# Encoder block on eight cores: every feed-forward pass with seven products for eight, memory products moved into the attention, PSUM banks split 4, 2 and 2

**Profile.** One profiled execution on the slowest core, in us unless ns is written; L12 is line 12 of the kernel. 1 busy time (PEld: TensorE's weight loads), 2 busy tenths in 40 slices (PEclk: granted clock), 3 DMA queues, 4 the chain that ended last, 5 costly groups with the idle time before them and its releaser, 6 DMA issues.

```text
span 3568.3 us, 46754 instructions; the slowest of 8 cores (3552.9 to 3568.3 us)
## 1 busy us (share of the span) xinstructions
PE 3336.3 (93%) x16504; PEld 1645.2 (46%) x16814; DVE 1949.3 (55%) x2998; ACT 730.9 (20%) x1319; POOL 357.7 (10%) x671
## 2 busy tenths in 40 slices
PE   6999898989979999999999999998897999999995
PEld 2444343434455445445445465664343444444442
DVE  5566667675673222222222635557757675766747
ACT  3111110202541001001011224333332112111122
POOL 0110101000101011011111000000100011110111
PEclk8999999999999999999999999999898999999998
DMA  5553536444857578478478443231424355464547
GB/s 138 83 96 69 93 63 98 73 76 80 195 108 127 84 115 141 75 119 143 73 118 138 78 94 63 51 69 37 97 66 82 65 95 95 74 105 72 87 77 173
DMA packets 146099, 337.62 MB, mean 95 GB/s; under 512 B 31312, under 2 KB 45904, under 8 KB 145360
## 3 DMA queue, kind: packets, MB, share of 16 engines
q0 software_dynamic: 96432, 283.88, 48.5%
q1 hardware_dynamic: 49440, 50.72, 4.9%
HBM read 589.02 MB, written 20.97 MB: 171 GB/s over the span
## 4 chain that ended last, share of the span: by engine, by line
PE 80%; DVE 10%; DMA 5%; issue 4%; ACT 1%; DVEq 0%; SPq 0%; ACTq 0%; POOL 0%; another core or an unknown queue 0%; POOLq 0%
PE ps L967 24%; PE ps L827 17%; PE ps L911 10%; PE ps L851 8%; PE ps L877 4%; PE ps L1107 4%; PE ps L762 3%; PE ps L835 3%; DMA wfm<-w1gu 2%; PE ps L1183 2%; DMA scr_t<-pf 1%; DVE XA L1557 1%; PE ps L1126 1%; PE ps L804 1%; PE ps L813 1%
## 5 line engine op out<-in xcount | busy, mean ns | idle before, releaser
L827 PE MATMUL ps<-XB,wfm 128*128 128x512 bf16 x2869 | 646.0, 381 | 22.9 <-DVE sg L1807 18.6
L827 PEld LDWEIGHTS ps<-XB,wfm 128*128 128x128 bf16 x2944 | 289.3, 98 | 359.5 <-issue 27.3
L1308 ACT COPY sgf<-ps 128x512 f32<-128x512 f32 x264 | 152.9, 586 | 882.5 <-PE ps L967 869.2
L967 PE MATMUL ps<-XA,wfm 128*128 128x512 bf16 x1380 | 314.1, 382 | 15.6 <-DVE HB L2106 7.7
L1751 DVE TENSOR_TENSOR sgf<-ps,sgf 128x512 f32<-128x512 f32 x264 | 180.0, 689 | 265.8 <-ACT sgf L1308 212.8
L851 PE MATMUL ps<-actb,wd 128*128 128x512 bf16 x1380 | 303.1, 379 | 1.5
L1618 DVE SCALAR_TENSOR_TENSOR HB<-ps,HB 128x1024 f32<-128x1024 f32 x224 | 270.9, 1222 | 50.5 <-PE ps L911 48.7
L967 PEld LDWEIGHTS ps<-XA,wfm 128*128 128x128 bf16 x1408 | 138.0, 98 | 186.4 <-issue 23.7
L851 PEld LDWEIGHTS ps<-actb,wd 128*128 128x128 bf16 x1408 | 137.8, 98 | 165.9
L2141 POOL DMA_DIRECT2D wfm<-w1gu x176 | 94.2, 535 | 1092.1 <-PE ps L827 368.7
L1355 ACT ACTIVATE sg<-sg 128x512 f32<-128x512 f32 x88 | 55.5, 631 | 708.8 <-DVE sg L1807 708.8
(11 more groups left out here) (241 smaller groups left out, 4507.5 us busy)
## 6 DMA issues: line engine op xcount, KB each, us to landing
wfm<-w1gu POOLq DMA_DIRECT2D x176, 512.0 KB, 7.6
wfm<-w2gu POOLq DMA_DIRECT2D x88, 512.0 KB, 6.7
wdq<-w2q POOLq DMA_DIRECT2D x104, 256.0 KB, 7.5
wdq<-w1q POOLq DMA_DIRECT2D x88, 256.0 KB, 8.4
wd<-w1d POOLq DMA_DIRECT2D x64, 352.0 KB, 4.4
wfm<-winqk POOLq DMA_DIRECT2D x32, 512.0 KB, 5.3
HB<-xT_oth SPq DMA_DIRECT2D x32, 256.0 KB, 11.6
HB<-xT_own SPq DMA_DIRECT2D x32, 256.0 KB, 13.6
```

The source lines that it names most:

```text
L827: ins = nc.tensor.matmul(ps[:], wt[:, k, :], XN[name][:, k, hs(hf)], start=k == 0, stop=k == KC - 1)
L967: ins = nc.tensor.matmul(ps[:], wt[:, at, :], rhs, start=i in (1, 2, 5) and k == 0, stop=k == 7, skip_group_check=True)
L1308: nc.scalar.copy(out=slot(i, part, q)[:], in_=PS[bank_of['a', p, part, q]][:]).then_inc(act_done.h, act_done.up(('snap', p, i, part, q)))
```

**Old kernel.**

| what | value |
|---|---|
| measured times, three runs | 3566.45, 3567.55 and 3762.48 us, median 3567.55 |
| span of the profiled execution | 3568.3 us (the cores: 3552.9 to 3568.3) |
| PE busy | 3336.3 us, 93% |
| VectorE busy | 1949.3 us, 55% |
| ScalarE busy | 730.9 us, 20% |
| GpSimd busy | 357.7 us, 10% |
| chain that ended last | PE 80%, DVE 10%, DMA 5%, issue 4%, ACT 1% |
| stages, from the chain of waits | pass 0 to 946 us, pass 1 to 2060, mixer and cross attention to about 2707, pass 2 to the end |

**Task.**

```python
D_MODEL, D_FF, MEM_LEN = 2048, 5632, 256
DILATED_PAIRS = ((128, 1), (512, 4), (2048, 16))      # 12 rotary heads of 128

def swiglu(x, w_gate, w_up, w_down):
    return (jax.nn.silu(x @ w_gate) * (x @ w_up)) @ w_down

def memory_cross_attention(u, m, w_cq, w_ck, w_cv, w_co):     # 4 heads of 512
    q, k, v = u @ w_cq, m @ w_ck, m @ w_cv            # reshaped into heads
    s = jnp.einsum('bshc,bmhc->bhsm', q, k) * (512 ** -0.5)
    o = jnp.einsum('bhsm,bmhc->bshc', softmax(s), v)
    return o @ w_co

    h = x
    h = h + 0.5 * swiglu(rmsnorm(h, g1), w1_gate, w1_up, w1_down)
    h = h + hybrid_mixer(rmsnorm(h, g2), positions, w_in, pool_w, pool_scale, w_out)
    h = h + memory_cross_attention(rmsnorm(h, g3), rmsnorm(mem, g4), w_cq, w_ck, w_cv, w_co)
    h = h + 0.5 * swiglu(rmsnorm(h, g5), w2_gate, w2_up, w2_down)
    return rmsnorm(h, g6)
```

**Patch.** All three passes use the block form with seven products for eight in the groups of pairs 2 to 17, and pass 1 gets the same group sizes as the others. In every pass the first group (four slices) is computed plainly, from tokens that are not yet normalised; VectorE multiplies the norm in behind, and normalises the tokens meanwhile. The token sums and first weight sums for the second group stand between the first group's down products. The memory products run in the attention, through the ring `A` of PSUM banks, which has four banks where it had three; the ring `V` has two where it had three. ScalarE writes the tokens times their gain for some of the norms. The rotary angles are computed in packed form, in four chunks in pass 0 and four in pass 1, three steps to a pair. The square sums of pass 0 are added on VectorE and not on TensorE. Moves of buffers that follow from this are left out of the diff below.

```diff
-G = 11
-NWD = 5
...
-def groups(p):
-
-    if p == 1:
-        return [(i * G, G) for i in range(NF // G)]
+def groups():
+
     return [(2 * sum(PAIRS[:i]), 2 * n) for i, n in enumerate(PAIRS)]
...
+def open_units(p):
+
+    if p == 1:
+        return [(part, f, hf) for f in range(4) for part in ('gate', 'up') for hf in range(2)]
+    return [(part, f, hf) for f0 in (0, 2) for hf in range(2) for f in (f0, f0 + 1) for part in ('gate', 'up')]
+
+
+def norm_steps(hf):
+    return [('stat', hf), ('root', hf), ('inv', hf)]
 
 
 def scales(hf, ks):
     return [('scale', hf, k) for k in ks]
 
 
-def squares(hf, ks):
-    return [('sq', hf, k) for k in ks]
-
-
-def block_sums():
+def open_steps(p):
+
+    units = open_units(p)
+    plain = [('g',) + u for u in units]
+    post = [('post',) + u for u in units]
+    if p == 0:
+        yield from [('in', 0, k) for k in range(KC)]
+        yield plain[0]
+        yield from norm_steps(0)
+        yield from scales(0, range(4))
+        for i in range(4):
+            yield plain[1 + i]
+            yield from [('in', 1, 4 * i + k) for k in range(2)]
+            yield post[i]
+            yield from [('in', 1, 4 * i + 2 + k) for k in range(2)]
+        yield from norm_steps(1)
+        held = scales(0, range(4, KC)) + scales(1, range(KC))
+        yield from weave([st for i in range(5, 16) for st in (plain[i], post[i - 1])] + [post[15]], held)
+    elif p == 1:
+        yield from plain[:3]
+        yield from norm_steps(0)
+        yield plain[3]
+        yield from norm_steps(1)
+        held = scales(0, range(KC)) + scales(1, range(KC))
+        yield from weave([st for i in range(4, 16) for st in (post[i - 4], plain[i])] + post[12:], held)
+    else:
+        yield from plain[:2]
+        yield from norm_steps(1)
+        held = scales(1, range(KC))
+        yield from weave([st for i in range(2, 16) for st in (post[i - 2], plain[i])] + post[14:], held)
+
+
+def first_sums():
 
     steps = []
     for n in range(4):
-        steps += scales(1, (2 * n, 2 * n + 1)) + scales(1, (8 + 2 * n, 9 + 2 * n)) + [('t', 1, n), ('t', 2, n)]
+        steps += [('t', 1, n), ('t', 2, n)]
+    steps += sums(2, 1)
+    steps += [('t', 3, n) for n in range(4)] + sums(2, 2) + [('t', 4, n) for n in range(4)]
     return steps
 
 
...
     for n in range(q, last):
         steps = opening(n)
-        if n > 2 and n == q and seven(gi - 1):
+        if n == q and seven(gi - 1):
             steps.append(('sum', 1, 'gate', n))
         if n > 2:
-            steps.append(('sum', 2, 'gate', n))
-        steps += [('sum', 1, 'up', n), ('sum', 2, 'up', n)] + (sums(n, 3, 4) if n < 2 else sums(n, 3))
+            steps += [('sum', 2, 'gate', n), ('sum', 1, 'up', n), ('sum', 2, 'up', n)]
+        steps += sums(n, 3)
         if seven(gi) and n > q:
             steps += acts(n - 1, 1, 2, 3, 4)
         steps += second(n) + others(n, seven(gi) and n == last - 1)
-        if p == 0 and n - 4 in range(16):
-            steps = list(weave(steps, [('ang', n - 4, i) for i in range(12)]))
+        if p < 2 and n - 4 in range(16):
+            steps = list(weave(steps, [('ang', p, (n - 4) // 4, 3 * ((n - 4) % 4) + i) for i in range(3)]))
         yield from steps
...
+MEMORY = [(kind, hh, u) for kinds in (('ck', 'cq'), ('cv', 'co')) for hh in range(4) for kind in kinds for u in range(4)]
+MEMORY_SHARE = (0, 7, 7, 7, 7, 3, 2, 2, 7, 7, 6, 5)
...
+            n = MEMORY_SHARE[3 * j + g]
+            yield from weave(list(weave(bulk, memory[:n])), held)
+            memory = memory[n:]
             held = att_steps(j, g)
-    yield from weave([('wop', i) for i in range(3)], held)
+    yield from weave(memory + [('wop', i) for i in range(3)], held)
     for i in range(4):
...
-        rings = {'A': [0, 1, 2], 'S': [3, 4], 'V': [5, 6, 7], 'F': list(range(8)), 'X': list(range(6)), 'P': []}
+        rings = {'A': [0, 1, 2, 7], 'S': [3, 4], 'V': [5, 6], 'F': list(range(8)), 'X': list(range(6)), 'P': []}
...
-                pe.wait_ge(dve_done, dve_done.at(('mn', KC - 1)))
-                project((kind, hh, u), 'F', wt, KC, lambda k: MN[:, k, :], 256)
+                pe.wait_ge(mn_in, 16)
+                project((kind, hh, u), 'A', wt, KC, lambda k: MNB[:, k, :], 256)
...
+            def plain(part, f, hf):
+
+                m = base + 2 * f + (part == 'up')
+                pe.wait_ge(w_in[m % NWFM], 16 * (m // NWFM + 1))
+                project_x((part, p, f, hf), 'F', WFM[m % NWFM], name, hf)
+                if hf == 1:
+                    pe_done.also(('wfm', m))
+
+            turn['F'] = 0
+            for st in open_steps(p):
+                if st[0] == 'g':
+                    plain(*st[1:])
+                elif st[0] == 'stat':
+                    stat(name, st[1], 'F')
+            pe_done.also(('open', p))
+            down_units_plain(p, 0)
+            for gi in range(1, len(PAIRS)):
+                turn['F'] = 0
                 for st in fast_steps(p, gi):
-                    if st[0] == 'sq':
-                        hf, c = st[1:]
...
-        ffn(1, 'f1w')
+        fast_ffn(1, 'f1w')
...
+            elif st[0] in ('ck', 'cq', 'cv', 'co'):
+                memory(*st)
...
+                elif st[0] == 'post' and st[1] == 'gate':
+                    part, f, hf = st[1:]
+                    act.wait_ge(dve_done, dve_done.at(('gate', p, f, hf)))
+                    nc.scalar.activation(out=SG[n % NSG][:], in_=SG[n % NSG][:], func=AF.Silu).then_inc(
+                        act_done.h, act_done.up(('silu', p, f, hf)))
+                    n += 1
...
+            place = {}
+            for st in open_steps(p):
+                if st[0] == 'in':
+                    hf, c = st[1:]
+                    dve.wait_ge(x_in[c][hf], 16)
+                    gained(name, c, hf)
+                    add_square(name, hf * KC + c, c, hf)
+                elif st[0] == 'inv':
...
+            ready = first_sums()
+
+            def sums_between(u):
+
+                if p == 1:
+                    dve.wait_ge(xh_out, 16)
+                for st in ready[u * len(ready) // 16:(u + 1) * len(ready) // 16]:
+                    if st[0] == 't':
+                        token_sum(*st[1:])
+                    else:
+                        weight_sum(*st[1:])
+
+            down_units_plain(p, 0, after, sums_between)
+            for gi in range(1, len(PAIRS)):
+                f0 = groups()[gi][0]
                 for st in fast_steps(p, gi):
                     if st[0] == 'ta':
...
+            if gi == 0 and i >= 2:
+                pool.wait_ge(pe_done, pe_done.at(('open', p)))
+                pool.wait_ge(dve_done, dve_done.at(('open', p)))
...
+        def angles(p):
+
+            for c in range(4):
+                n = 4 * p + c
+                if n:
+                    sp.wait_ge(tab_out, tab_out.at(n - 1))
+                if p == 1 and c == 0:
+                    sp.wait_ge(dve_done, dve_done.at(('open', 1)))
+                for e in range(2):
+                    rows, cols = slice(64 * e, 64 * e + 64), slice(512 * e + 128 * c, 512 * e + 128 * c + 128)
+                    nc.sync.dma_start(out=PI[rows, :], in_=(pos_oth, pos_own)[p][rows, cols]).then_inc(
+                        pos_in.h, pos_in.up(n, 16))
+                sp.wait_ge(dve_done, dve_done.at(('angles', n)))
+                for e in range(2):
+                    cols = slice(512 * e + 128 * c, 512 * e + 128 * c + 128)
+                    for twice in range(2):
+                        nc.sync.dma_start(out=scr_t[p][64 * twice:64 * twice + 64, cols],
+                                          in_=PF[64 * e:64 * e + 64, :]).then_inc(tab_out.h, tab_out.up(n, 16))
+
+        angles(0)
         sp.wait_ge(pe_done, pe_done.at(('m', 0, 3, 'up', NF // 2 - 1)))
-        sp.wait_ge(tab_out, 256)
```

More of the change, by code:

```diff
@@ L163, in others @@
     steps += [('m', 5, 'gate', q), ('m', 5, 'up', q)]
-    if q >= 2:
-        steps += sums(q, 4)
+    steps += sums(q, 4)
     steps += [('m', 7, 'gate', q), ('snap', 3, 'gate', q), ('add', 22, 'gate', q)]
@@ L306, in mixer_order @@
     held = []
+    memory = list(MEMORY)
     for j in range(4):
@@ L329, in mixer_order, with wo_order @@
         yield ('wo', i)
[L332 to L344, removed]
+def wo_order():
+    return [(oc, hf) for oc in range(KC) for hf in range(2)]
 def cross_order():
@@ L443, in program, with at @@
     c_at = top[0]
[L444 to L454, removed]
+    def at(place):
+        top[0] = place
+    KB = 1024
+    at(b_at)
     TX = {i: sb("tx%d" % i, [128, 8, 512], BF16) for i in (1, 2, 4)}
@@ L478, in program @@
     MK = sb("mk", [128, 128], F32)
-    angle_end = top[0]
-    top[0] = angle_end - 3 * 512
+    at(angle_at)
     PF = sb("pf", [128, 128], F32)
     KF = sb("kf", [128, 128], F32)
-    top[0] = c_at + 4 * 4096
-    CMB.update({(4, part): sb("cmb4%s" % part, [128, 8, 128], BF16) for part in ('gate', 'up')})
-    top[0] = c_at
+    at(c_at + 16 * KB)
```

(86 more changed lines are left out.)

664 lines of the change are left out of this document (262 added, 402 removed).

**After the run.** New time over old: 0.9689, so faster.

| | before | after |
|---|---|---|
| median of five measured times | 3567.55 us | 3464.69 us |
| ratio, 95% interval | 1 | 0.9689 (0.9662 to 0.9716) |
| span of the profiled execution | 3568.3 us | 3465.8 us |

A forecast was written before the change was run, and what follows sets the result against it. The prediction took TensorE to bound the kernel; its terms, led by -97 us for fewer matmuls in the middle pass and -45 for angles in pass 0, summed to about -116 us, so 3450 us, range 3405 to 3505.

The forecast's parts named there:

- price for the move: Mixer attention: memory products, about 110 us of PE, move in; gaps filled against loads bunched seven to a block: 0.
- the one it named first: TensorE bounds the kernel; the middle pass drops from 4224 to 3776 matmuls of 512 columns, -97 us.
- 22 us given back for angles, the opening and the memory norm: Pass 1 angles +12, late down tiles in the opening +5, memory norm on top of the mixer's last norm +5.
- Forecast -53: Pass 0: -20 square sums and norm, -45 angles, +5 opening, and its share of +14 for plain first groups.
- -45 for the angles: Pass 0: packed angles, a quarter of the steps per pair, spread over passes 0 and 1, cut round-trip waits: -45 us.
- its term (-8 forecast): Pass 0 opening: -20 for square sums and norm, +5 for late down tiles, share of +14 for plain first groups.
- Forecast +12: Pass 2: its share of +14 us for plain first groups in passes 0 and 2, and +5 for late down tiles.
- Sums between the first down products: Each pass's opening: VectorE becomes slower than PE there and late down tiles wait, +5 us each, +15 in all.
- The bank split: PSUM banks split (4, 2, 2): claimed to change little, with no us figure given.
- The side that the forecast named as strongest: Bunched memory loads starve PE in attention some 60 us, three openings stall 20 us each, angle waits stay: near 3590 us.

**Why the prediction was right in its total and wrong in its price for the move.**

The forecast was 3450 us, 117 us less than before; measured were 3464.69 us, 103 us less. The main cause of the measured gain is the one it named first: TensorE bounds both kernels, and the middle pass with seven products for eight has 448 fewer matmuls of 512 columns. Apart from the products that moved, that pass is 92 us shorter. Pass 0 is 71 us shorter, mostly by a round trip of VectorE that went, and the mixer gave 85 us back, as the moved products cost it more than their matmuls. The stages, on core 2, the slowest of both profiles: pass 0 945.7 to 874.5 us, the keys and values of the other tokens 65.4 to 62.7, pass 1 1045.0 to 842.2 us (with the memory products in the first figure and not in the second), mixer 495.1 to 691.1 us, cross attention 134.4 to 122.5, pass 2 882.6 to 872.8 us. A seven group below is a group of slices computed with seven products for eight.

- **Pass 1.** Forecast were -97 us for the matmuls, with 22 us given back for angles, the opening and the memory norm, so -75. Measured: 202.8 us less, and without the 111 us set for the memory products 92 us less. In the 749.4 us behind the opening PE is busy for 735.0, so the matmul count is the gain; this is read from the count and the trace, and no run has the middle pass alone put back. The give-back was 17 us too high: no wait for an angle shows in pass 1. What does show is one wait of 7.8 us for the memory's square sum, one of 6.3 us for scaled tokens and 4.4 us of small ones, 18.5 in all; the forecast didn't see that the old pass had one of 18.6 us in its own opening, which went.
- **Pass 0.** Forecast -53, of it -45 for the angles; measured -71.2: 12.2 in the opening and first group, 58.7 in the four seven groups, which went from 154 to 164 us each to 146 to 148. The forecast read one such group as 167.21 us; it took 163.5, as that window ran 4 us into the next group. The mechanism was as forecast. In the kernel before VectorE stood for 10.41 us at a chunk's first step, with the weight sums for TensorE behind it. The kernel before with its angle steps moved to the second half of each pair, with all their work, took 3520 us instead of 3568. VectorE's waits for the positions of a chunk fell from 70.0 to 12.8 us by this, and the four groups took 600.1 us, where they had taken 644.5 and take 585.8 in the changed kernel. So 44 of the 58.7 us come from where the steps stand. The other 14 us would be the smaller number of steps, which no run tests alone. The opening came out near its term (-8 forecast).
- **Pass 2.** Forecast +12, measured -9.8. Sums between the first down products were expected to hold PE for 5 us in each pass; PE waits there for 1.7 us in pass 0 and under 1 us in pass 2, and 15.4 us of waits for token sums in the old opening went. The seven groups of pass 2 take 145.6 us in both kernels.
- **The mixer: the step that failed.** The forecast moved 111 us of memory products into the attention and set 0 for the move itself: gaps filled against loads bunched. The stretch from pass 1 to the cross attention has a median over the cores of 490 us before and 676 after, 186 more. So the move cost about 75 us beyond the 111, where the forecast had 0. With the memory products left out the stretch is 534 us with four and two banks, and 498 with the three and three of the kernel before; with the products and three and three banks it is 685. On equal banks, then, the products cost 187 us. The stretch also runs at a lower granted clock: on core 2 it is 0.92 where it was 0.96, with PE idle for 110 us where it was for 44. The loads of 512 KB for products that keep PE busy for under 2 us each crowd the DMA engines, which were busy for 0.60 of the stretch where they had been for 0.37. With a quarter of each memory load the stretch was 644 us, without the staging stores 648, with both 636. So crowding is worth 40 of the 75 us, and the two are mostly one cause. What it delays most is ScalarE. It waited 65 us for stores of staged products, in a fixed order ahead of the exponentials and the rotary halves; with the short loads 11 us were left, and the store to the DRAM buffer `scr_a` landed in 2.1 us instead of 6.0. No run traces the other 35 us of the 75 to a cause.
- **The bank split.** The forecast said that it changes little, and in the whole kernel that held: with three and three banks the two fastest executions were 14 us slower, and the ratio's interval (0.9679 to 0.9817) overlaps that of four and two (0.9663 to 0.9704). It hides two effects. Without memory products the ring of two banks for value products cost 36 us: 534 us against 498 with three, and 35.1 us of waits for VectorE to empty a bank, of which 1.0 was left with three. With the memory products woven in, PE waits for this only 11.6 us; that other work then stands between the value products is the likely reason, read from the order of the program.
- **The side that the forecast named as strongest.** Loads that starve PE in the attention by 60 us was the right place, and 75 us is near its size, but only half the mechanism: PE's own waits for query, key and value weights are 34.7 us, and they shrank little when the loads were cut to a quarter (26.3 us left). It didn't turn the result, since the openings didn't stall and the waits for angles did go.

That the total was so near is luck: the error of the mixer (85 us on core 2) was met by errors of the other sign, 22 us in pass 2, 18 in pass 0, 17 in pass 1, 12 in the cross attention and 3 in the stage of the other tokens. Of the 12 us, 7.2 are a wait for square sums in the cross attention that went; the forecast had no term for it.

The Trainium skill, in "DMA: Bandwidth & Descriptors", section "Issuing engines are not separate DMA queues", says that transfers started by different engines run on the same 16 DMA engines and interleave. The trace agrees: the stores are issued by SyncE and the loads by GpSimd, and 128 KB stored to `scr_a` take 6.0 us beside loads of 512 KB and 2.1 us beside loads of 128 KB. The section "Anatomy of one DMA — SWDGE (gpsimd) path" of that page gives about 2.0 us plus the bytes at 436 GB/s for a transfer that GpSimd issues; for 128 KB that is an estimate of 2.3 us. The loads of 128 KB that GpSimd issued here had medians of 3.5 to 6.5 us, and the measurement decides. The uncrowded stores of 128 KB, which SyncE issued, took 2.1 and 2.3 us.

What stays open: 17.8 us of waits for query and key weights are left even without stores and with short loads. A load in a ring of five buffers waits for the tile five loads back, and that may be the key tile of the block before, held until the block ends; this was only read from the code and not tried. How much of the 35 us without a shown cause is the lower clock isn't known. The last 8 us between 498 and 490 us weren't followed up either.

**What to carry to other kernels.**

When work moves to another stage, price its transfers and its place in each engine's order there, and not its matmuls alone: 64 products worth 111 us of TensorE cost 187 us where their loads were bunched and their results went out through two small buffers, 40 of them by crowded transfers. A chunked side job whose next load waits for its last store belongs in the part of the loop that leaves half an iteration between the two; moving it there, with all its work kept, was worth 48 us. And a bank taken from one ring for another is judged with the work in place that fills the ring's gaps: the same split costs 36 us of the stretch without the memory products, and gains 3 to 10 with them.

**What the runs showed of the hardware that was not expected.**

A store of 128 KB to the DRAM buffer `scr_a`, issued by SyncE, takes three times as long (6.0 against 2.1 us to landing, and 19.02 us in one place of the chain) when the 64 loads that GpSimd issues beside it are of 512 KB and not of 128. The store to `scr_b` of the same size kept its median of 2.2 and 2.3 us, but ScalarE waited 41.3 us for such stores beside the full loads and 10.9 beside the short ones. And small waits went with a lower clock. The mixer without memory products on core 2, first with two banks for value products, then with three (stretch, us; PE busy and the other engines; PEclk, DMA share, GB/s):

```profile
1773.18:2302.48 529.30, 465.04 (x3134) 292.83 (x3134) 284.67 (x480) 194.06 (x385) 31.94 (x60) 0.94 0.36 74
```

```profile
1775.58:2275.47 499.89, 453.82 (x3132) 290.71 (x3133) 283.73 (x480) 194.22 (x385) 31.95 (x60) 0.96 0.40 78
```

PE is idle for 64.3 us in the first and for 46.1 in the second. The granted clock was 0.94 with the more waits and 0.96 with the fewer, and PE's busy time for the same products was 11 us longer in the first.
